# The first projections of a two-model kernel computed as their inputs land, and the order of one layer's later projections

## What was changed

The loads are put in the order of use: x, then for each chunk the two blocks of `ada` for its shift and scale, with two weight units behind each of the first four pairs. VectorE forms shift and scale chunk by chunk, GpSimd multiplies x by the inverse deviation, and ScalarE applies scale and shift in one operation. TensorE computes the first eight tiles together in four cleared banks, over each chunk and unit as they come. The levels of the first layer stand later among the tiles of jobs 7 to 10, two of them in the middle of a job; norm and rotation of A stand ahead of VectorE's waits for levels. Clearing of buffers and the gates' bounds move behind the reading of the first two banks; drains of jobs 2 and 3 on ScalarE move ahead of the gates' logarithm, and each decay moves behind one more drain. The four dot products that stood in the levels move into attention, and one reciprocal moves from attention to the levels. The second model's Silu moves behind attention. The second layer stays as it is.

```diff
-        ADA_LEVELS, ADA_UNITS, ADA_OUT = [4, 0], [[0] * 6 + [1] * 6, [0] * NATT], [(5, 5, 4, 0), (0, 0, 0, 0)]
+        ADA_LEVELS, ADA_UNITS, ADA_OUT = [4, 0], [[0] * 4 + [1] * 6 + [2] * 2, [0] * NATT], [(5, 5, 4, 0), (0, 0, 0, 0)]
...
+        LEVELS_MID = [{9: (2,), 10: (3,)}, {}]
+        LEVELS_AT = [{7: (0,), 8: (1,), 10: (4, 5)}, {5: (0,), 6: (1,), 7: (2,), 8: (3,), 9: (4, 5)}]
+        ada_row = lambda n: n % 2 * DC + n // 2 if n < 2 * DC else n % ADA
...
+            sp.dma_start(xT[:, :, :], io["xT_in"]).then_inc(sem("x_in"), 16)
+            sp.dma_start(consts[:, 0:FIRST], io["consts"][:, 0:FIRST]).then_inc(sem("ones_in"), 16)
...
-            load_ada(4)
-            sp.dma_start(xT[:, :, :], io["xT_in"]).then_inc(sem("x_in"), 16)
-            sp.dma_start(consts[:, 0:FIRST], io["consts"][:, 0:FIRST]).then_inc(sem("ones_in"), 16)
-            load_ada(12)
+            for c in range(DC):
+                load_ada(2)
+                if c < RING // 2:
+                    for k in (2 * c, 2 * c + 1):
+                        load_unit(io["stream_first"][k], k)
+            sp.dma_start(consts[:, FIRST:N_CONST], io["consts"][:, FIRST:]).then_inc(sem("consts_in"), 16)
             for l in range(DEPTH):
 
                 turns = iter(ADA_TURNS[l][1:])
-                for k in range(U_LAYER):
+                for k in range(0 if l else RING, U_LAYER):
...
-                    if k == RING + 2:
+                    if k == RING + 6:
...
+            def start_tiles():
+
+                b = [open_job("in", 0, k) for k in range(4)]
+                pe.wait_ge(sem("zero_set"), 1)
+                for bank in b:
+                    mm(bank[:, :], zero[:, :], xT[:, 0:2])
+                steps = []
+                for n in range(RING):
+                    steps += [(c, i) for c in range(n) for i in (2 * n, 2 * n + 1) if i < RING]
+                    steps += [(n, i) for i in range(min(2 * n + 2, RING))]
+                for c, i in steps:
+                    if c == 0:
+                        pe.wait_ge(sem(f"unit_in{i}"), 16)
+                    pe.wait_ge(sem("h_ready"), c + 1)
+                    ins = nc.tensor.matmul(b[i // 2][:, i % 2 * T:(i % 2 + 1) * T], ring[:, i, c], hT[:, c],
+                                           start=False, stop=True, skip_group_check=True)
+                    if c == DC - 1:
+                        ins.then_inc(filled("in", 0, i // 2)[0] if i % 2 else sem("units_used"), 2 if i in (2, 4, 6) else 1)
+                state["unit"] = RING - 1
...
                     norm_stat(0)
+                    start_tiles()
                     pe.wait_ge(sem("consts_in"), 16)
-                for k in range(4):
-                    if l and not k:
+                for k in range(4 if l else 0):
+                    if not k:
...
                         tile_nat(b, 0, None)
+                        for n in LEVELS_MID[l].get(k, ()):
+                            level(l, n)
                         tile_nat(b, 1, filled("in", l, k)[0])
                     else:
                         tile_T(b, 0, hT, None)
+                        for n in LEVELS_MID[l].get(k, ()):
+                            level(l, n)
                         tile_T(b, 1, hT, filled("in", l, k)[0])
-                    if k >= 5 and k < 10:
-                        level(l, k - 5)
-                    if k == 9:
-                        level(l, 5)
+                    for n in LEVELS_AT[l].get(k, ()):
+                        level(l, n)
...
+                        if o:
+                            shift(c, full, "h_ready")
+                            continue
+                        wait(sem("first_mods"), c + 1)
+                        A(hT[:, c], hT[:, c], ACT.Identity, bias=mod[:, 0, 0, c:c + 1], scale=gscale[:, 0, 0, c:c + 1])\
+                            .then_inc(sem("h_ready"), 1)
...
+                for k in (2, 3) if l == 0 else ():
+                    drain(qB[:, 2 * k - 4:2 * k - 2], "in", l, k)
                 wait(sem("f_ready"), l + 1)
                 A(C2, fk, ACT.Ln).then_inc(sem("logf"), 1)
-                drain(qB[:, 0:2], "in", l, 2)
-                drain(qB[:, 2:4], "in", l, 3)
+                for k in (2, 3) if l else ():
+                    drain(qB[:, 2 * k - 4:2 * k - 2], "in", l, k)
                 for k in range(4, 11):
+                    if l == 0 and k == 10:
+                        decay(l, 5)
...
-                    if k - 4 < NDEC:
+                    if l and k < 10:
...
+                    if l == 0 and 5 <= k < 10:
+                        decay(l, k - 5)
...
+            pool.wait_ge(sem("rstd_first"), 1)
+            for c in range(DC):
+                G.tensor_tensor(hT[:, c], xT[:, c], rstd[:, :], ALU.mult).then_inc(sem("h_scaled"), 1)
...
-            do_ada(14)
-            invert_std(0)
-            do_ada(2)
-            mods(0, 0, 2)
+            first_b = col("bada", 0, 0, 2 * DC).rearrange("p (a c) -> p a c", c=DC)
+            for c in range(DC):
+                do_ada(2)
+                m = mod[:, 0, 0:2, c]
+                seq(V.tensor_tensor(m, m, first_b[:, :, c], ALU.add))
+                seq(V.scalar_tensor_tensor(out=gscale[:, 0, 0, c:c + 1], in0=mod[:, 0, 1, c:c + 1], scalar=1.0, in1=col("ng1", 0, c),
+                                           op0=ALU.add, op1=ALU.mult), "first_mods")
+                if c == 0:
+                    wait(*freed("norm", 0, 0))
+                    seq(V.reciprocal(rstd[:, :], std[:, :]), "rstd_first")
...
-                for z in (vA, vC, vB, Cx[:, :, 0:1]):
-                    seq(V.memset(z, 0.0))
+                def clear():
+                    for z in (vA, vC, vB, Cx[:, :, 0:1]):
+                        seq(V.memset(z, 0.0))
+
+                if l:
+                    clear()
                 if l == 0:
                     wait(sem("consts_in"), 16)
 
@@ -1891,6 +1945,9 @@
                     seq(V.tensor_scalar(fk[:, 2 * k:2 * k + 2], b, -80.0, -1.0, ALU.max, ALU.mult), freed("in", l, k)[0],
                         freed("in", l, k)[1])
                     dve.sem_inc(sem("fx_ready"), 1)
+                if l == 0:
+                    clear()
+                    bounds()
...
-                beside = {3: norm_A, 7: lambda: (rotary_A(0), keys_A())}
+                turn = lambda: (rotary_A(0), keys_A())
+                beside = {3: norm_A, 7: turn} if l else {7: lambda: roots_C(3)}
+                before = {} if l else {2: norm_A, 4: turn}
...
-                    if step == 1:
-                        do_ada(ADA_LEVELS[l])
+                    if step in before:
+                        before[step]()
...
-                          {0: lambda: roots_C(3), 1: lambda: roots_C(0), 2: lambda: roots_C(1), 3: lambda: roots_C(2), 4: norm_C, NATT + 2: lambda: roots_B(0), NATT + 3: lambda: roots_B(1)})
+                          {0: lambda: None if l == 0 else roots_C(3), 1: lambda: roots_C(0), 2: lambda: roots_C(1), 3: lambda: roots_C(2), 4: norm_C, NATT + 2: lambda: roots_B(0), NATT + 3: lambda: roots_B(1)})
```

More of the change, by code:

```diff
@@ L659, in load_ada @@
                     arrived = sem(f"ada_first{n // 2}") if n < 16 else sem(f"ada_in{n % ADA_RING}")
-                    sp.dma_start(ada_slot(n), io["ada"][n // ADA, n % ADA]).then_inc(arrived, 16)
+                    sp.dma_start(ada_slot(n), io["ada"][n // ADA, ada_row(n)]).then_inc(arrived, 16)
                     ada_n[0] += 1
@@ L667, in load_unit @@
                     .then_inc(sem(f"unit_in{u % RING}"), 16)
-            load_ada(4)
-            sp.dma_start(xT[:, :, :], io["xT_in"]).then_inc(sem("x_in"), 16)
-            sp.dma_start(consts[:, 0:FIRST], io["consts"][:, 0:FIRST]).then_inc(sem("ones_in"), 16)
-            load_ada(12)
+            for c in range(DC):
[4 more added lines that the diff above has]
+            sp.dma_start(consts[:, FIRST:N_CONST], io["consts"][:, FIRST:]).then_inc(sem("consts_in"), 16)
             for l in range(DEPTH):
                 turns = iter(ADA_TURNS[l][1:])
-                for k in range(U_LAYER):
+                for k in range(0 if l else RING, U_LAYER):
                     load_unit(io["stream_first"][l * U_LAYER + k], l * U_LAYER + k)
-                    if l == 0 and k == 1:
-                        sp.dma_start(consts[:, FIRST:N_CONST], io["consts"][:, FIRST:]).then_inc(sem("consts_in"), 16)
-                    if l == 0 and k == RING - 1:
+                    if l == 0 and k == RING + 1:
                         sp.dma_start(mixc, io["mixer_consts"]).then_inc(sem("mixc_in"), 16)
-                    if l == 0 and k == RING:
+                    if l == 0 and k == RING + 4:
                         sp.dma_start(crow[:, 1], io["c_rows"][:, 1]).then_inc(sem("c2_in"), 16)
-                    if k == RING + 2:
+                    if k == RING + 6:
                         load_ada(ADA_LEVELS[l])
@@ L1291, in norm @@
                         wait(sem("h_scaled"), 8 * o + c + 1)
```

(38 more changed lines are left out.)

## The program it belongs to

```python
mod = jax.nn.silu(c) @ w_ada[l] + b_ada[l]
sh1, sc1, g1, sh2, sc2, g2 = jnp.split(mod[:, None, :], 6, axis=-1)
h = rms_norm(x, norm_g[l, 0]) * (1.0 + sc1) + sh1
parts = jnp.split(h @ w_in[l], split_idx, axis=-1)
aq, ak, av, bq, bff, bfb, bi, bg, cq, ck, cv = parts
o_a = mixer_a(...)   # attention with rotated, normalized q and k
o_b = mixer_b(...)   # linear recurrence with forget gates bff, bfb, both ways
o_c = mixer_c(...)   # attention with windows
mix = jnp.concatenate([o_a, o_b, o_c], axis=-1) @ w_out[l]
x = x + g1 * mix
...
```

## The kernel as it stood

| what | value |
|---|---|
| median time | 2516.19 us |
| the profiled execution's own time | 2517.34 us |
| its span | 2515.5 us |
| TensorE busy | 2433.3 us (97%) |
| TensorE weight loads busy | 2286.2 us (91%) |
| VectorE busy | 1623.8 us (65%) |
| ScalarE busy | 848.1 us (34%) |
| GpSimd busy | 287.6 us (11%) |
| chain that ended last | PE 85%, DMA 6%, DVE 5%, ACT 2%, issue 1% |

### Profiler output for the unedited kernel

How to read it: one execution, slowest core, us unless ns; L and a number is a source line. 1 busy time by engine, 2 the same in 40 slices (tenths; PEclk the granted TensorE clock), 3 DMA queues, 4 the chain that set the end, 5 groups by cost and what they waited for, 6 DMA issues and landing times.

```text
span 2515.5 us, 45757 instructions
## 1 busy us (share of the span) xinstructions
PE 2433.3 (97%) x17188; PEld 2286.2 (91%) x17188; DVE 1623.8 (65%) x3768; ACT 848.1 (34%) x2205; POOL 287.6 (11%) x378
## 2 busy tenths in 40 slices
PE   5989999999999999999999999999999999999999
PEld 4878889888888978999999999988899999999998
DVE  6785664673665552795887883334639958878634
ACT  2542120344211112323665540022622246655300
POOL 0020110011010001010111111100300101111111
PEclk8999999999999999999999999989999999999999
DMA  9337888422887852599999999963037989999997
GB/s 368 111 121 297 305 281 325 161 68 93 319 304 285 322 187 85 186 414 361 391 405 384 406 405 414 392 213 123 18 107 278 415 329 410 408 375 413 407 414 295
DMA packets 172064, 729.14 MB, mean 290 GB/s; under 512 B 19216, under 2 KB 19728, under 8 KB 146960
## 3 DMA queue, kind: packets, MB, share of 16 engines
q1 hardware_dynamic: 143568, 523.86, 55.8%
q0 software_dynamic: 27648, 201.34, 19.7%
q10 hardware_dynamic: 704, 2.10, 0.4%
HBM read 724.07 MB, written 1.05 MB: 288 GB/s over the span
## 4 chain that ended last, share of the span: by engine, by line
PE 85%; DMA 6%; DVE 5%; ACT 2%; issue 1%; SPq 0%; DVEq 0%; ACTq 0%
PE banks L732 37%; PE lev L1103 22%; PE banks L1049 20%; DMA ring<-in_peer_u 3%; PE lev L732 2%; DMA extra<-in_ada 2%; DMA arena<-in_ada 1%; PE banks L1030 1%; PE lev L1030 1%; DVE arena L1754 1%; DVE arena L1922 1%; ACT arena L1363 0%; PE lev L873 0%; ACT arena L1337 0%; DVE arena L1838 0%
## 5 line engine op out<-in xcount | busy, mean ns | idle before, releaser
L732 PE MATMUL banks<-hT,ring 128*128 128x256 f32 (+1 forms) x3024 | 632.7, 371 | 22.4 <-ACT hT L1281 22.2
L732 PEld LDWEIGHTS banks<-hT,ring 128*128 128x128 f32 x3024 | 554.5, 192 | 97.5 <-issue 21.5
L1049 PE MATMUL banks<-hT,ring 128*128 128x160 f32 x4096 | 579.2, 301 | 3.0 <-DMA ring<-in_peer_u 2.9
L1103 PE MATMUL lev<-arena,ring 128*128 x4096 | 576.5, 301 | 0.0
L1049 PEld LDWEIGHTS banks<-hT,ring 128*128 128x128 f32 x4096 | 559.2, 190 | 4.6 <-DMA ring<-in_peer_u 2.1
L1103 PEld LDWEIGHTS lev<-arena,ring 128*128 128x128 f32 x4096 | 558.9, 190 | 0.0
L1725 POOL DMA_INDIRECT arena<-in_peer_rows,keysb x192 | 183.9, 958 | 1138.6 <-DVE consts L2132 680.7
L732 PE MATMUL banks<-arena,ring 128*128 128x256 f32 (+2 forms) x1648 | 284.7, 334 | 5.9 <-issue 4.6
L732 PEld LDWEIGHTS banks<-arena,ring 128*128 128x128 f32 x1648 | 258.7, 192 | 30.7 <-issue 4.9
L2179 DVE SCALAR_TENSOR_TENSOR extra<-consts,chT 128x192 bf16<-128x192 f32 x640 | 223.9, 410 | 17.8 <-ACT arena L1410 17.7
L2144 DVE CUSTOM_DVE_ANT_0 arena<-arena 128x1024 f32<-128x1024 f32 x64 | 78.2, 1222 | 165.7 <-DMA arena<-in_peer_rows,keysb 165.7
(11 more groups left out here) (280 smaller groups left out, 2303.8 us busy)
## 6 DMA issues: line engine op xcount, KB each, us to landing
ring<-in_peer_u SPq DMA_DIRECT2D x256, 512.0 KB
ring<-in_peer_v SPq DMA_DIRECT2D x256, 512.0 KB
ring<-in_stream_first SPq DMA_DIRECT2D x192, 512.0 KB
arena<-in_ada SPq DMA_DIRECT2D x104, 512.0 KB, 5.2
extra<-in_ada SPq DMA_DIRECT2D x88, 512.0 KB, 5.2
ring<-in_stream_nsa SPq DMA_DIRECT2D x45, 512.0 KB
ring<-in_stream_fox SPq DMA_DIRECT2D x41, 512.0 KB
arena<-in_peer_rows,keysb POOLq DMA_INDIRECT x192
```

The source lines that it names most:

```text
L732: ins = nc.tensor.matmul(o, lhsT, rhs, start=start, stop=stop, **kw)
L1049: ins = nc.tensor.matmul(banks[k // 2 % 4][:, (k % 2) * ND:(k % 2 + 1) * ND], ring[:, u % RING, c], hT[:, c, NS:T], start=c == 0, stop=c = ...
L1103: ins = nc.tensor.matmul(lev[c // 4][:, (c % 4) * T + NS:(c % 4 + 1) * T], ring[:, u % RING, c], a[:, bass.ds(g, 1), k], start=False, stop ...
```

## Measured

New time over old: 0.998, so close to no change.

The changed kernel takes 2509.36 us (median of 7 runs), the kernel before in the same comparison 2516.23 us (median of 7). That is 6.9 us less; the ratio is 0.998 with an interval of 0.9971 to 0.9989, or 2.8 to 7.3 us less. So the kernel is faster, and whether by more than 0.2% (5.0 us) stays open. The forecast was 2507 us in a range of 2500 to 2513.

What follows compares the result with a forecast made beforehand. The prediction took TensorE as the bound in the first 140 us. Attention's first maximum 14 us earlier, less 5 us for dot products moved into attention, gave -9 us: 2507 us, range 2500 to 2513.

Steps and rivals of the forecast that it cites:

- TensorE is the bound there and starts late: In the first 140 us TensorE is the bound; before the change it waits until 35.84 us for shift and scale.
- The eight tiles end near 49 us, 17 us earlier: At the kernel's start, the last chunk is ready near 42 us and the first eight tiles end near 49 us.
- The half clock that was allowed for: In the first eight tiles, their end near 49 us was taken with some half clock included.
- The forget chain starts 6 us earlier: After the eight tiles, the forget gates' chain gains only 6 us, as its first bank fills where it filled before.
- 3 us of new waits at levels 4 to 7: In the first layer, levels 4 to 7, now in a row, were taken to add 3 us of new waits.
- The first maximum comes 14 us earlier: At attention's start, the first maximum moves from 139.65 to about 125.5 us.
- Attention pays 5 us for four more dot products: In attention's steps VectorE is full, so the four moved dot products, 4 x 1.25 us, land on the path.
- What follows shifts: Everything behind attention is unchanged and only shifts in time.
- The forecast of -9 us: For the whole kernel: -14 us at the first maximum of attention and +5 us in attention make -9 us.

Runs made afterwards that it cites:

- the start alone: The changed kernel with the first layer's levels, decays, norm, rotation and four dot products put back where they stood before; 2519.65 us, ratio to before 1.0015.
- the new order alone: The kernel before, its start kept, with only later levels and decays, norm and rotation ahead, four dot products moved into attention; 2522.11 us, ratio 1.0025.

## Review

### Why the prediction was right, and which of its steps missed

The main cause: the kernel is faster because the first eight tiles end 14.5 us earlier (52.26 against 66.77 us), and because the levels now stand late enough among the tiles that TensorE waits little for VectorE (0.51 and 2.17 us). With the start alone, the levels and the four dot products in their old place, TensorE waited 13.79 us for level 0, and the kernel took 2519.65 us, 0.15% more than before. With the new order alone the first maximum of attention stayed at 139.97 us, and it took 2522.11 us, 0.25% more. Together they take 2509.36 us, 0.2% less. Neither part gains by itself.

Point by point, as the forecast put it:

- *TensorE is the bound there and starts late.* Right. Its tiles, which began at 35.84 us, now begin at 22.52 us, and run without a break from 29.55 to 52.26 us.
- *The eight tiles end near 49 us, 17 us earlier.* Mis-sized by 3 us: they end at 52.26 us, 14.5 us earlier. The forecast took the end from the last chunk, ready near 42 us, with some 7 us of products behind it. The last chunk was ready at 44.78 us (its blocks landed only just before VectorE took them up at 41.19 us; the forecast had 37 us, and its own 13.5 MB at 407 GB/s behind 2 us make 35). But this chunk did not set the end: at 22.71/104 = 0.218 us for each matmul instruction, TensorE came to the last sixteen, which are this chunk's, only near 48.8 us. TensorE's own work set it. The 128 instructions took 28.4 us (1.97 + 3.72 + 22.71). They began at 22.52 us, because the inverse deviation was ready at 19.90 us and GpSimd's and ScalarE's operations on the first chunk came behind it. Two waits, for the second and third chunk, added 0.37 and 0.97 us. The sum of this work from its start is what the forecast left out. A second thing missed is VectorE's chain for a chunk, taken as 2.9 us, as it is in the later chunks (35.19 to 38.11 us in the rows below): for the second and third chunk it took 4.2 and 4.7 us (19.94 to 24.14 to 28.84 us), while GpSimd ran its eight multiplications from 19.99 to 29.48 us. By the rows that cost TensorE at most the two waits, 1.3 of the 3 us; no run changed it. The half clock that was allowed for did not come: the granted clock was 1.00.
- *The forget chain starts 6 us earlier.* Wrong. The add of one to the exponentials began at 55.73 us, 1.3 us later than before (54.40). The first bank filled later, at 49.82 us against 46.15, and the clearing of buffers and the gates' bounds that were put behind it held VectorE from 51.63 to 55.70 us. It cost little here, as the levels had been put late: level 0's queries were ready at 78.88 us, and TensorE came to it at 84.42 us. That slack of 5.5 us was luck: the forecast did not count on it. With the old order the same chain, with four dot products in it, was the wait of 13.79 us.
- *3 us of new waits at levels 4 to 7.* The size held, the place only in part. From the end of the eight tiles to the first maximum it was 72.9 us before and 76.3 after, 3.4 us more. TensorE waited 2.17 us for level 6 and 0.51 for level 4, as forecast, but also 2.4 us for the weights behind the eight tiles, which no term foresaw: the ring's slots come free only in the last pass, and the DMA moved 0 GB/s from 45 to 50 us.
- *The first maximum comes 14 us earlier.* 11.1 us, by the sum of the above.
- *Attention pays 5 us for four more dot products.* Right in sum: 4.4 us. Its parts are not equal, though. The two steps that got a second product grew from 2.78 to 4.20 us, 2.8 us together; the two steps that had none before and got one account for the remaining 1.6 us. With four products of the first steps cut to 8 columns attention became shorter by 2.0 us, 0.5 us for each, where a whole product takes 1.2 to 1.3 us. Whether the products had to leave the levels is not shown: between 95 and 119 us VectorE stood 2.20, 3.23 and 2.27 us waiting for levels from TensorE, and no run put products there.
- *What follows shifts.* Nearly. The output projection began 6.7 us earlier, the long run of products with hT behind it (220.00 us before, 214.02 after) 6.0 us. Between them TensorE waits over 4 us in both kernels, and the 32 matmuls behind that wait took 6.16 us against 5.14, with a granted clock of 0.50 from 195 to 200 us in the changed kernel. Later the lead wanders in work that the change leaves as it was: 5.3 us at 1006.62 us, 8.6 us at 2463.96 us in these two executions, whose spans are 2515.5 and 2506.9 us. No run shows why; the medians differ by 6.9 us.

The forecast of -9 us was therefore 2 us too large, mainly by the tiles (2.5 us), and the direction and the range held. The rows of the changed kernel that the second point rests on (on VectorE the two dot products of a chunk, then the two small operations; on TensorE the products of the first chunks; on ScalarE the last chunk):

```profile
18.15 1.75 DVE L1931 RECIPROCAL rstd<-std 128x256 f32<-128x256 f32 x1 [3.62 <-ACT std L1305]
...
19.94 1.23 DVE L1797 CUSTOM_DVE_ANT_0 arena<-arena 128x1024 f32<-128x1024 f32 x1
19.99 9.49 POOL L1745 TENSOR_TENSOR hT<-xT,rstd 128x256 f32<-128x256 f32 x8 [10.03 <-DVE rstd L1931]
...
22.52 1.97 PE L847 MATMUL banks<-hT,ring 128*128 128x256 f32 x8 [0.72 <-ACT hT L1324]
...
24.14 1.72 DVE L1797 CUSTOM_DVE_ANT_0 arena<-arena 128x1024 f32<-128x1024 f32 x1
...
24.86 3.72 PE L847 MATMUL banks<-hT,ring 128*128 128x256 f32 x16 [0.37 <-ACT hT L1324]
...
25.90 1.62 DVE L1797 CUSTOM_DVE_ANT_0 arena<-arena 128x1024 f32<-128x1024 f32 x1
...
27.57 0.56 DVE L1926 TENSOR_TENSOR mod<-mod,params 128x2 f32<-128x2 f32 x1
28.16 0.64 DVE L1927 SCALAR_TENSOR_TENSOR gscale<-mod,params 128x1 f32<-128x1 f32 x1
...
35.19 1.22 DVE L1797 CUSTOM_DVE_ANT_0 arena<-arena 128x1024 f32<-128x1024 f32 x1
...
37.72 0.16 DVE L1926 TENSOR_TENSOR mod<-mod,params 128x2 f32<-128x2 f32 x1
37.92 0.16 DVE L1927 SCALAR_TENSOR_TENSOR gscale<-mod,params 128x1 f32<-128x1 f32 x1
38.11 1.23 DVE L1797 CUSTOM_DVE_ANT_0 arena<-arena 128x1024 f32<-128x1024 f32 x1
...
44.18 0.60 ACT L1324 ACTIVATE hT<-hT,mod,gscale 128x256 f32<-128x256 f32 x1 [2.48 <-DVE gscale L1927]
```

### What to carry to other kernels

An earlier start of the bounding engine is worth only as much as the next chain can follow: here tiles that ended some 14.5 us earlier made the kernel 3.6 us slower, until the levels were put behind more tiles and four dot products were moved out of the chain. When work is moved into a stage whose steps have some slack, spread it one piece to a step: of four pieces of 1.05 us, one to a step, half lay on the path (2.0 us), while a second piece in a step cost all of its 1.4 us. For the end of a stage, add up the bounding engine's own work from its start as well as the last input: the last chunk was ready at 44.8 us, and TensorE, busy without a gap, came to it 4 us later. Tiles that are computed together release their buffers together; here the loads behind them paused and TensorE waited 2.4 us for them.

### What the runs showed of the hardware

While GpSimd ran two-input multiplications, VectorE's two-input dot products over 1024 columns went from 1.22 us to 1.62 and 1.72, and even operations over 2 columns and 1 column went from 0.16 us to 0.56 and 0.64. A dot product that began at 19.94 us, 0.05 us before GpSimd did, still took 1.23 us. The Trainium skill, "GPSIMD Engine Reference", section "Specifications", says that GpSimd and VectorE share their interfaces to the on-chip memory and that instructions of VectorE with two inputs from there contend. By that rule these operations should slow down beside GpSimd, and the rows agree; the loss on the tiny operations, 0.4 to 0.5 us each, is what I had not expected. Beside GpSimd's two larger multiplications, over 512 columns (98.03 to 102.01 us), a two-input difference over 1024 columns took 2.00 us in place of 1.23, while an operation over 512 columns with one of its two inputs in a bank kept its 0.69 us.

A gap on TensorE can cost more than its length. In the kernel with the start alone the granted clock was 0.50, the 1.2 GHz level, after 13.79 us without matmuls, and the next two groups of matmuls lost 3.0 us. The Trainium skill, "TensorE: Matmul & The Clock Gate", section "HAM oscillation — how this bites in real kernels", describes a wait that lets the clock drop, so that the next tile starts slow; this wait agrees with it. In the changed start, with TensorE busy 3.9 to 4.4 us out of 5, the clock stayed at 1.00, the 2.4 GHz level. The same short wait did not always end the same way: after 2.17 us of waiting for level 6 the granted clock stayed at 1.00 in the changed kernel, while in the kernel with the new order alone it was 0.50 from 135 to 141 us behind that wait, with TensorE busy again since 132.96 us.
